# Key transposes over three PSUM banks, the prompt's value sums one unit later, and value loads issued by SyncE

## The edit

Three things change, and nothing of the arithmetic.

*Banks.* A table `TP_BANK` gives each transpose group its bank: those of the key units go round banks 0, 1 and 7, the others take 0 or 1, whichever the group before did not use; the transposes of the projection's new keys also go round 0, 1, 7. A group waits for the copy of the group that last used its own bank (`tp_before`). Bank 7 holds the sums of the paged values, which are made in the phases after the keys.

*Sums.* "probs" now ends with its transposes. The value sum and VectorE's `take` are a step "sum" of their own, which stands behind the next key or value unit (for the last head: at the end of `ORDER`). Scores wait for the sums placed before them.

*Loads.* SyncE issues the value units too, behind the key units. It reads the 32 page numbers of group 0 once at the start of the layer's stage and holds them for keys and values; those of group 1 are read as they are needed. The first half of `w_o` is issued behind value unit 39. GpSimd keeps the stores, which now follow directly on each other.

```diff
+                heads = [h for h, at in enumerate(HEAD_PLACES[kind]) if at == (phase, n)]
+                steps += [(kind, h) for h in heads]
+                if kind == "probs" and heads:
+                    turned = heads[0]
...
             steps.append(("key", g, n) if phase < 2 else ("value", g, n))
+            if turned is not None:
+                steps.append(("sum", turned))
+                turned = None
...
-    return steps
+    return steps + [("sum", turned)]
...
+        TP_BANK[_u] = (0, 1, 7)[(4 * _k + _x) % 3] if _step[0] == "key" else None
+for _u in range(ATT_UNITS):
+    if TP_BANK[_u] is None:
+        TP_BANK[_u] = next(b for b in (0, 1) if b != TP_BANK.get(_u - 1))
...
+        tp_before = [next((y for y in reversed(range(x)) if tp_bank[y] == tp_bank[x]), None) for x in range(len(tp_bank))]
...
+                held = page_numbers(sp, range(PAGES * GSEQ))
...
-                        numbers = page_numbers(sp, range(first, first + PAGES // 2))
+                        numbers = page_numbers(sp, range(first, first + PAGES // 2)) if g else held[first:first + PAGES // 2]
...
-                sp.wait_ge(d_scored, SCORES * (L + 1))
-                load(names[L, "wo", 0])
+                for n in range(2 * NU, UNITS):
...
+                        numbers = page_numbers(sp, [PAGES * (GSEQ + s) + c for s in range(GSEQ)]) if g else held[c::PAGES]
+                    position_free(sp, L, n)
...
+                    if n == 3 * NU:
+                        sp.wait_ge(d_scored, SCORES * (L + 1))
+                        load(names[L, "wo", 0])
...
                 sp.wait_ge(d_o, OUTS * (L + 1))
+                sp.wait_ge(pv_done, 2 * HEADS * (L + 1))
...
-                if u >= 2:
-                    pe.wait_ge(tp_free, u - 1)
-                for o, src in zip(dst(bank(u % 2)), parts):
+                if tp_before[u] is not None:
+                    pe.wait_ge(tp_free, tp_before[u] + 1)
+                for o, src in zip(dst(tp(u)), parts):
...
-                    bank6_free(n, before("probs", ("score", n)))
+                    bank6_free(n, before("sum", ("score", n)))
...
-                    pe.wait_ge(tp_free, u + 1)
-                    bank6_free(before("score", ("probs", n)), n)
+
+                def head_sum(n):
+                    m, h = HEAD_ORDER[n]
+                    pe.wait_ge(tp_free, units + UNIT_AT["probs", n] + 1)
+                    bank6_free(before("score", ("sum", n)), n)
...
-                    elif step[0] == "probs":
+                    elif step[0] == "sum":
                         take(step[1])
```

More of the change, by code:

```diff
@@ L198, in attention_order @@
             steps.append(("key", g, n) if phase < 2 else ("value", g, n))
+            if turned is not None:
+                steps.append(("sum", turned))
+                turned = None
             for kind in ("probs", "score"):
-                steps += [(kind, h) for h, at in enumerate(HEAD_PLACES[kind]) if at == (phase, n)]
+                heads = [h for h, at in enumerate(HEAD_PLACES[kind]) if at == (phase, n)]
+                steps += [(kind, h) for h in heads]
+                if kind == "probs" and heads:
+                    turned = heads[0]
             if phase in (1, 2) and n == 0:
@@ L226 @@
     ATT_UNITS += 2 + _step[2] if _step[0] == "turn" else UNITS_OF.get(_step[0], 0)
+TP_BANK = {}
+for _step in ORDER:
+    for _x in range(2 + _step[2] if _step[0] == "turn" else UNITS_OF.get(_step[0], 0)):
+        _u = UNIT_AT[_step] + _x
+        _k = sum(y[0] == "key" for y in ORDER[:ORDER.index(_step)])
+        TP_BANK[_u] = (0, 1, 7)[(4 * _k + _x) % 3] if _step[0] == "key" else None
+for _u in range(ATT_UNITS):
+    if TP_BANK[_u] is None:
+        TP_BANK[_u] = next(b for b in (0, 1) if b != TP_BANK.get(_u - 1))
 SCORES = GROUPS * (NU + 1)
@@ L489, in hybrid_decode_step, with tp @@
                 u += n
+        tp_bank = []
+        for u0, name in sorted((u0, name) for (_, name), u0 in tp_at.items()):
+            if name == "att":
+                tp_bank += [TP_BANK[x] for x in range(ATT_UNITS)]
+            else:
+                tp_bank += [(0, 1, 7)[x % 3] if name == "k" else x % 2 for x in range(6)]
+        tp_before = [next((y for y in reversed(range(x)) if tp_bank[y] == tp_bank[x]), None) for x in range(len(tp_bank))]
         loads = [0] * NSLOT
+        def tp(u):
+            return bank(tp_bank[u])
         def slot_view(s, k=KD):
@@ L652, in _ @@
                         load_pages(sp, L, dst, "cache_sb_k", loaded, numbers)
-                sp.wait_ge(d_scored, SCORES * (L + 1))
-                load(names[L, "wo", 0])
+                for n in range(2 * NU, UNITS):
+                    g, k = divmod(n - 2 * NU, NU)
+                    m, c = VALUE_UNITS[k]
+                    dst, loaded = att[L]["units"][n % POSITIONS], value_unit_in[n % POSITIONS]
+                    numbers = []
+                    if m:
+                        numbers = page_numbers(sp, [PAGES * (GSEQ + s) + c for s in range(GSEQ)]) if g else held[c::PAGES]
+                    position_free(sp, L, n)
+                    if m:
+                        load_pages(sp, L, dst, "cache_sb_v", loaded, numbers)
+                    elif c < SWA_TILES - 1:
+                        sp.dma_start(dst, window_rows(L, "cache_swa_v", g, "near")[:, c]).then_inc(loaded, 16)
+                    else:
+                        load_far(sp, L, dst, "cache_swa_v", g, loaded)
+                    if n == 3 * NU:
+                        sp.wait_ge(d_scored, SCORES * (L + 1))
+                        load(names[L, "wo", 0])
                 last = max(n for n in range(UNITS) if n % POSITIONS < 2)
@@ L766, in _ @@
                             .then_inc(stored_kv, 16)
[L767 to L783 removed]
+                for w, out in enumerate((swk_s, swv_s)):
+                    for b in range(NS):
+                        pool.dma_start(out[L, b, PAST - DEC:PAST].rearrange("t h d -> t (h d)"),
+                                       kv[DEC * b:DEC * b + DEC, 2, w, :]).then_inc(stored_win, 16)
                 if L == 0:
@@ L1205, in copy_unit @@
                 act.wait_ge(tp_full, u + 1)
-                act.copy(dst, src(bank(u % 2))).then_inc(tp_free, 1)
+                act.copy(dst, src(tp(u))).then_inc(tp_free, 1)
             def to_feature(u, dst, gains=None):
```

25 lines of the change are left out of this document (4 added, 21 removed).

## What the kernel has to compute

```
h = x @ w_in                                  -> q_a, k_a, v_a, q_b, k_b, v_b
o_a = dilated softmax attention(q_a, window cache + k_a, v_a)
o_b = stick-breaking attention(q_b, paged cache + k_b, v_b)
x = LayerNorm(alpha * x + concat(RMSNorm(o_a), RMSNorm(o_b)) @ w_o)
x = LayerNorm(alpha * x + FFN(x))             layer 0: dense SwiGLU, layer 1: top 2 of 8 experts
```

## The kernel as it stood

| | us |
|---|---|
| median of three runs (lowest, highest) | 2231.55 (2222.41, 2233.89) |
| the profiled execution's own time | 2232.54 |
| its span, first to last instruction | 2230.8 |
| busy PE / PEld / DVE / ACT / POOL | 1960.8 / 895.3 / 681.1 / 305.3 / 135.2 |
| attention stage of layer 0, first key transpose to last select | 113.6 to 332.7 |
| attention stage of layer 1, the same | 763.1 to 986.6 |
| mean granted TensorE clock, share of full | 0.921 |

### Its profile

One profiled execution on the slowest core, in us unless ns is written; L12 is line 12 of the kernel. 1 busy time (PEld: TensorE's weight loads), 2 busy tenths in 40 slices (PEclk: granted clock), 3 DMA queues, 4 the chain that ended last, 5 costly groups with the idle time before them and its releaser, 6 DMA issues.

```text
span 2230.8 us, 23850 instructions
## 1 busy us (share of the span) xinstructions
PE 1960.8 (88%) x9394; PEld 895.3 (40%) x9394; DVE 681.1 (31%) x1058; ACT 305.3 (14%) x661; POOL 135.2 (6%) x248
## 2 busy tenths in 40 slices
PE   8988777999989988778899999999998899979783
PEld 5555323777446454234233342233342233423231
DVE  0144533343031354424412123121223212131114
ACT  0055212000000255130000010000000000000000
POOL 0002520000000003500000000000000000000000
PEclk9999878999999999668799998999998899989997
DMA  9376967799985567855389895587495589999992
GB/s 321 109 257 216 274 195 273 294 367 383 353 312 174 202 216 235 268 189 187 114 327 346 329 393 189 193 314 290 183 377 219 218 330 386 361 336 356 395 393 79
DMA packets 227251, 610.83 MB, mean 274 GB/s; under 512 B 13506, under 2 KB 16578, under 8 KB 224066
## 3 DMA queue, kind: packets, MB, share of 16 engines
q1 hardware_dynamic: 207298, 483.17, 59.6%
q0 software_dynamic: 19840, 126.11, 16.4%
HBM read 603.33 MB, written 72.74 MB: 303 GB/s over the span
## 4 chain that ended last, share of the span: by engine, by line
PE 79%; DVE 8%; ACT 4%; DMA 4%; issue 3%; SPq 2%; DVEq 0%; ACTq 0%
PE psum L1111 25%; PE psum L1122 12%; PE psum L1025 8%; PE psum L803 5%; PE psum L838 5%; DMA ring<-in_we_up 4%; PE psum L1042 3%; PE psum L840 3%; PE psum L1002 3%; PE psum L1129 2%; PE psum L903 2%; SPq L690 2%; PE psum L959 2%; ACT ring L1206 2%; PE psum L1089 2%
## 5 line engine op out<-in xcount | busy, mean ns | idle before, releaser
L1111 PE MATMUL psum<-ring,kv_or_h 128*64 128x512 f32 (+1 forms) x3072 | 602.9, 552 | 24.1 <-DMA ring<-in_we_up 12.4
L1111 PEld LDWEIGHTS psum<-ring,kv_or_h 128*64 128x64 f32 x3072 | 225.2, 140 | 395.7 <-issue 367.2
L1122 PE MATMUL psum<-ring,kv_or_h 128*64 128x512 f32 x1344 | 308.9, 615 | 15.5 <-ACT kv_or_h L1369 12.1
L1730 DVE TENSOR_SCALAR q_or_o<-q_or_o 128x512 f32<-128x512 f32 (+1 forms) x48 | 18.9, 394 | 604.6 <-ACT q_or_o L1362 604.6
L1122 PEld LDWEIGHTS psum<-ring,kv_or_h 128*64 128x64 f32 x1344 | 96.9, 142 | 205.4 <-issue 183.8
L803 PE MATMUL psum<-ident,ring 128*128 128x128 f32 (+1 forms) x952 | 143.9, 292 | 35.1 <-ACT ring L1206 27.2
L1025 PE MATMUL psum<-xT,ring 128*128 128x288 f32 x704 | 173.1, 410 | 0.4 <-ACT xT L1217 0.4
L803 PEld LDWEIGHTS psum<-ident,ring 128*128 128x128 f32 (+1 forms) x952 | 106.0, 146 | 111.2 <-issue 43.1
L1025 PEld LDWEIGHTS psum<-xT,ring 128*128 128x128 f32 x704 | 135.1, 192 | 38.1 <-ACT xT L1217 0.5
L1206 ACT COPY ring<-psum 128x512 f32<-128x512 f32 (+1 forms) x240 | 127.8, 572 | 119.0 <-PE psum L803 118.2
L1731 DVE RECIPROCAL q_or_o<-q_or_o 128x512 f32<-128x512 f32 (+1 forms) x48 | 141.7, 2953 | 1.7
(11 more groups left out here) (223 smaller groups left out, 1349.1 us busy)
## 6 DMA issues: line engine op xcount, KB each, us to landing
ring<-in_we_gate SPq DMA_DIRECT2D x56, 2048.0 KB, 12.8
ring<-in_we_up SPq DMA_DIRECT2D x56, 2048.0 KB, 15.8
ring<-in_we_down SPq DMA_DIRECT2D x56, 2048.0 KB, 15.9
ring<-in_cache_sb_k SPq DMA_DIRECT2D x128, 256.0 KB, 3.5
ring<-in_cache_sb_v POOLq DMA_DIRECT2D x128, 256.0 KB, 3.7
out<-in_cache_swa_k POOLq DMA_DIRECT2D x16, 2040.0 KB, 11.4
out<-in_cache_swa_v POOLq DMA_DIRECT2D x16, 2040.0 KB, 11.4
ring<-in_w_in SPq DMA_DIRECT2D x12, 2048.0 KB, 20.3
```

Source lines behind the costliest of these rows:

```text
L1111: last = pe.matmul(b[BT * h:BT * h + BT, 0:width], x[:, k % FPC, k // FPC, :], moving, start=k == 0, stop=k == KD - 1)
L1122: last = pe.matmul(b[BT * h:BT * h + BT, :], hT_of[:, j, half, :], f[:, h * CH:(h + 1) * CH], start=first and half == 0 and j == 0, stop=f ...
```

## Measured

Faster: a run takes 3.1% less time than it did.

The changed kernel takes 2157.55 us (median of 4 runs, 2157.11 to 2160.64) against 2228.81 us of the kernel before (4 runs, 2222.41 to 2233.89): a ratio of 0.9685, 95% interval [0.9656, 0.9714].

What follows compares the result with a forecast made beforehand. The prediction took TensorE to bound the kernel (79% of the chain). Savings of 25.7 us in layer 0 and 24.4 in layer 1, together 50.1, off 2232.5 gave 2182 us; range 2160 to 2205 (own range 2170 to 2195).

Steps and rivals of the forecast that it cites:

- Third bank: Key transposes: fewer waits for ScalarE's copies, a plain key unit 3.1 us instead of 3.46, 19 us over both layers.
- The key phases: From first key transposes to head 7's score, banks and sums together: 14.2 us less in each layer.
- The rival that ScalarE takes the gain away: Key phases: ScalarE becomes the bound, the third bank's 19 us are lost, 2201 us; chance 0.11.
- two places per layer: TensorE's transposes waiting for ScalarE: total from 27.2 to some 8 us, nearly all left at two places per layer.
- The two VectorE stretches: Stretches where TensorE waits for VectorE: savings inside hidden; score at (1, 11) to head 7's transposes stays 32 us.
- Sums in the value phases: Heads 7 to 14: copy and take waits go, 10.2 us per layer, and 1.3 more in layer 0.
- the take wait: Value phases: TensorE's 0.66 us wait per head for VectorE to take the sum before the next score; to go.
- That the clock of the value phases stays at 0.65 to 0.75: Value phases: TensorE's granted clock, 0.72 and 0.65 before, stays within 0.65 to 0.75, so no gain was counted.
- a rival at 0.13: Value phases: without pauses TensorE may hold the upper clock, busy time shrinking 41 us, perhaps half gained: 2162 us; chance 0.13.
- GpSimd's work was hidden, so taking it away brings nothing: Value loads moved from GpSimd to SyncE: worth 0 us either way, unless SyncE runs out of time.
- Slower, because SyncE can't feed the stream: Group 1's loads: SyncE at 5.0 us per unit instead of 3.2 holds TensorE up, about 2270 us; chance 0.04.
- the lead of nine units: Loads on SyncE: units are loaded nine ahead of TensorE, so SyncE keeps up at 4.5 us per page unit.

Runs made afterwards that it cites:

- e1: Kernel before with only the third bank for key transposes, sums and loads as before: 2199.45 us, ratio 0.9895 to the kernel before.
- e6: Kernel before with value loads on SyncE and four unused identity transposes in each of a head's two pauses, from the tenth value unit: 2204.32 us, ratio 0.9906.
- e7: Changed kernel with TensorE again waiting for ScalarE's copy behind each head's transposes, from the tenth value unit of a layer: 2190.84 us, ratio 0.9846.
- e11: e10 plus unused identity transposes: 18 ahead of head 7's score, 9 ahead of its transposes, 6 ahead of group 1's first value unit: 2157.38 us, ratio 0.9677.
- e4: Kernel before with the third bank and the later sums, value loads left on GpSimd: 2183.77 us, ratio 0.9819 to the kernel before.
- e8: e4 with GpSimd's 16 stores of the sample rows moved ahead of all value loads: 2160.49 us, ratio 0.9707 to the kernel before.
- e10: Changed kernel with the value sums of heads 8 to 15 in bank 2, apart from the scores in bank 6: 2160.97 us, ratio 0.9702.
- e3: Kernel before with only the value loads moved to SyncE, banks and sums as before: 2227.56 us, ratio 1.0005 to the kernel before.

## Review

### Why the prediction was wrong, step by step

*Third bank: right, sized a little low.* A plain unit takes 2.97 us, not 3.1. The key phases gave 14.9 and 16.5 us for 14.2 and 14.2. Banks alone measured 23 us for 19. The rival that ScalarE takes the gain away is refuted by e1. TensorE's wait for ScalarE at the transposes was to fall to some 8 us, nearly all at two places per layer, and fell to 15.8 only. One place per layer, in the first VectorE stretch, holds half of that (3.94 and 3.93 us); most of the other half is what I had left out, 0.3 to 0.4 us at the fourth group behind a score and 0.19 us behind a head's transposes.

*The two VectorE stretches: right.* 31.9 and 32.2 us.

*Sums in the value phases: the mechanism right, its size too large.* Both pauses went, but the moved sum got a new one of 0.42 us on the bank that it shares with the score. I had named the take wait as gone and overlooked that the sum now follows the next head's score, and so waits for the semaphore that VectorE raises behind it (`masked`; 0.42 us at 10 places). In the last value phase idle time fell by 13.5 us.

*That the clock of the value phases stays at 0.65 to 0.75: the step that failed.* The forecast took TensorE's busy time there as given. It was not: 20.2 us of the last value phases' 33.7 us came from the same 207 matmuls at a higher clock. I had this as a rival at 0.13, with 2162 us as its time, which is 4.5 us off (near by luck in part, since it counts no gain of the loads), and held against it that long runs of value products ran slowly too (288.24 in the earlier trace rows). That was a misreading: those runs last 3.38 us and stand right behind a head's two pauses, so they say nothing about what happens without them. e6 shows the clock as a cause by itself (22 us with no wait removed, granted clock 1.00 for 0.83 and 0.74), e7 its reverse (10 us of pauses cost 32 to 36). How long or how frequent pauses must be to cost the clock is not worked out here: e6 held 1.00 with 0.19, 0.22 and 0.73 us per head, and e7 lost it in layer 1 with 0.62 and 0.42. The Trainium skill's rule, that activity releases the upper clock ("TensorE: Matmul & The Clock Gate", "Part 1: The HAM clock gate"), is borne out by e6 and e7. In e11 a filled wait with 2.38 us left idle was followed by products at the upper level, and one with 3.00 us left idle by its loss.

*"GpSimd's work was hidden, so taking it away brings nothing": the second step that failed.* Hidden it was, at the old pace. At the changed kernel's pace the same queue costs 28 to 30 us (e4). I worked out whether SyncE could feed the new pace, and never asked it of GpSimd, whose 7.98 us of stores stood in front of the loads. e8 shows that the stores' place is the cause; whether it is their time in the queue or their transfers is open. Without this part the change would have come to 2183.77 us, by chance the forecast: two errors, the clock left out and the loads priced at nothing, would have cancelled there. The rule of the Trainium skill that the issuing engine decides only the issuing time ("DMA: Bandwidth & Descriptors", "Issuing engines are not separate DMA queues") agrees with e8, where GpSimd issues the loads and the ratio is 0.9707 against 0.9685 to 0.9695. What misled me was to take issuing time as cheap.

*Slower, because SyncE can't feed the stream: refuted.* The one wait for a value unit is 0.98 us. The estimate of 4.5 us per page unit was right (4.65), and the lead of nine units carried it.

*Not explained by the change's instructions:* the 3.4 us ahead of the first key transposes and the 5.5 us behind the w_o products of layer 1. The first differs from run to run with no difference in the granted clock (1.00). The second goes with the clock: 0.91 in the w_o products and 0.50 in the first gathers before, 0.95 and 0.68 after; e10 shows the same stretch going the other way by 4 us.

### What to carry to other kernels

Where a stretch shows a granted clock below 1 and TensorE pauses in it again and again, price a removed pause twice: its own length, and the busy time of the stretch at the upper level. Fillers in the pauses of the old kernel show whether there is such a second price before anything is rebuilt. And when a change speeds up a consumer, recount every queue that feeds it at the new pace, with all that stands in it: "hidden" holds for one pace only.

### What was not expected of the hardware

- Sixteen small stores on GpSimd took 7.98 us of its queue (0.50 us each). Moving them ahead of the loads was worth 25 us of kernel time (0.9819 to 0.9707): two waits of TensorE for one value unit, 4.76 and 4.23 us, went, and the clock was kept behind them. Part of it is not issuing time, as the last unit's transfers also landed sooner.
- Some 56 useless transposes in a phase of 207 matmuls lowered TensorE's busy time in it, from 36.99 to 35.53 us in layer 0 (e3 and e6).
- Pauses of 0.62 us before each score leave the clock at 1.00 in layer 0 and let it fall in layer 1 of one and the same execution (e7). With one pause of 0.42 us per head (after) it stayed up for the whole phase in layer 0.
